# Differential attention: order of the score matmuls, the coefficient on another engine, splits and value tiles at other places

## What was changed

- The two 64-row matmuls of each bank are followed at once by map 1's full matmul of that bank; the signal that map 0's scores are complete comes after the last 64-row matmul of map 0.
- The coefficient of the difference is computed by GpSimd in one operation from VectorE's reciprocal of map 1's sum. VectorE takes that reciprocal ahead of the next maxima.
- The output of the values is no longer divided by map 0's sum; EPS times the square of that sum is added to the sum of squares instead.
- The split of head 1's queries stands before the loop, the others in iterations 4, 8, 10, 17 and 20 instead of 3, 5, 7, 11 and 13.
- Value tile 15 is computed in iteration 0, tiles 16 and 17 in iteration 1.

```diff
-SPLIT_AT = {1: (1, 0), 3: (1, 1), 5: (2, 0), 7: (2, 1), 11: (3, 0), 13: (3, 1)}
+SPLIT_AT = {4: (1, 1), 8: (2, 0), 10: (2, 1), 17: (3, 0), 20: (3, 1)}
...
+            def coefficient(u):
+
+                r = u % 3
+                pool.wait_ge(coef_ready, 2 * u + 1)
+                pool.tensor_scalar(coef[:, r:r + 1], rec[:, r:r + 1], sums[:, u, 0:1], nlam[:, 0:1], ALU.mult,
+                                   ALU.mult).then_inc(coef_ready, 1)
+
+            stack_queries(0)
+            stack_keys(0)
+            pool.wait_ge(small_in, 3)
+            for u in range(TILES):
+                coefficient(u)
+                if u == 2:
+                    stack_queries(1)
+                elif u in SPLIT_AT:
+                    hd, is_k = SPLIT_AT[u]
+                    (stack_keys if is_k else stack_queries)(hd)
...
                 pe.wait_ge(e_done, 2 * u)
                 for p in range(3):
                     mm = low_scores(u, 0, p, False)
+                    if p == 2:
+                        mm.then_inc(s_ready, 1)
                     low_scores(u, 1, p, True)
+                    mm = stacked_scores(u, 1, False, (p,))
                 mm.then_inc(s_ready, 1)
-                stacked_scores(u, 1, False).then_inc(s_ready, 1)
...
-            pe.wait_ge(v_ev, 15)
+            pe.wait_ge(v_ev, 13)
             for u in range(TILES + 3):
+                if u == 1:
+                    pe.wait_ge(v_ev, 15)
                 if u < TILES:
                     scores(u)
-                if u == 1:
-                    for n in range(15, 18):
-                        v_last(n)
+                if u == 0:
+                    v_last(15)
+                elif u == 1:
+                    v_last(16)
+                    v_last(17)
...
+                elif n == 12:
+                    qk_high(1, 0)
...
-                act.activation(tmp[:, 3, 0:P], ps[:, 7, 0:P], ACT.Square, scale=rec[:, u % 6, 0:1],
+                act.activation(tmp[:, 3, 0:P], ps[:, 7, 0:P], ACT.Square,
                                accum_out=ss[:, hd, t:t + 1]).then_inc(o_ss, 1)
...
-                act.activation(attended(hd, t), ps[:, 7, 0:P], ACT.Copy, scale=rec[:, u % 6, 0:1]).then_inc(o_done, 1)
+                act.activation(attended(hd, t), ps[:, 7, 0:P], ACT.Copy).then_inc(o_done, 1)
...
+            def add_floor(h0_, h1):
+
+                at = slice(h0_ * QT, h1 * QT)
+                dve.wait_ge(o_ss, 1 + h1 * QT)
+                link(dve.scalar_tensor_tensor(floor[:, at], sums[:, at, 0], P * EPS, sums[:, at, 0], ALU.mult, ALU.mult))
+                dve.tensor_tensor(ssf[:, at], ssf[:, at], floor[:, at], ALU.add).then_inc(o_floor, 1)
+
+            def reciprocal(u):
 
                 r = u % 3
                 dve.wait_ge(e_done, 2 * u + 2)
-                link(dve.reciprocal(rec[:, u % 6], sums[:, r]))
-                link(dve.scalar_tensor_tensor(coef[:, r:r + 1], sums[:, r, 0:1], nlam[:, 0:1],
-                                              rec[:, u % 6, 1:2], ALU.mult, ALU.mult))
-                dve.scalar_tensor_tensor(probs(u, 0), probs(u, 1), coef[:, r:r + 1], probs(u, 0), ALU.mult,
+                dve.reciprocal(rec[:, r:r + 1], sums[:, u, 1:2]).then_inc(coef_ready, 1)
+
+            def difference(u):
+
+                dve.wait_ge(coef_ready, 2 * u + 2)
+                dve.scalar_tensor_tensor(probs(u, 0), probs(u, 1), coef[:, u % 3:u % 3 + 1], probs(u, 0), ALU.mult,
                                          ALU.add).then_inc(pd_ready, 1)
...
             for u in range(TILES + 3):
+                if 1 <= u <= TILES:
+                    reciprocal(u - 1)
                 if u < TILES:
                     for m in range(2):
                         maxima(u, m)
```

More of the change, by code:

```diff
@@ L198, in build @@
             nmx = sb("nmx", [P, 2, 2], F32, s)
-            sums = sb("sums", [P, 3, 2], F32, s)
-            rec = sb("rec", [P, 6, 2], F32, s)
+            sums = sb("sums", [P, TILES, 2], F32, s)
+            floor = sb("floor", [P, TILES], F32, s)
+            rec = sb("rec", [P, 3], F32, s)
             coef = sb("coef", [P, 3], F32, s)
@@ L224, in build @@
         raw_used = [sem(f"raw_used{s}") for s in range(SLOTS)]
-        rl_in = sem("rl_in")
+        small_in = sem("small_in")
         rl_exp = sem("rl_exp")
@@ L290, in build @@
         outs = sem("outs")
-        lam_p = sem("lam_p")
         lam_e = sem("lam_e")
@@ L307, in build @@
         o_sd = sem("o_sd")
+        o_floor = sem("o_floor")
+        coef_ready = sem("coef_ready")
         o_rec = sem("o_rec")
@@ L767, in stack_keys @@
                     pool.dma_start(keys_of(hd)[to, m, LAT:UNIT], kcL[r, hd]).then_inc(qk_in, 16)
-            for hd in range(NH):
-                stack_queries(hd)
-                stack_keys(hd)
+            def coefficient(u):
[13 more added lines that the diff above has]
+                    (stack_keys if is_k else stack_queries)(hd)
             pool.wait_ge(o_rec, 1)
@@ L1111, in context_scores, with stacked_scores @@
                               tile_position=(m * DH, 0)).then_inc(s_ready, 1)
-            def stacked_scores(u, m, begin):
+            def stacked_scores(u, m, begin, spans=range(3)):
                 hd, q = u // QT, u % QT
-                for p in range(3):
+                for p in spans:
                     mm = pe.matmul(ps[:, 3 * m + p, 0:CH], queries(hd)[:, m, (q - 1) * P:q * P],
@@ L1536, in _ @@
             root_copy(0, 0)
-            act.wait_ge(rl_in, 1)
+            act.wait_ge(small_in, 1)
             act.activation(lnorm[:, 8:16], lnorm[:, 0:8], ACT.Exp).then_inc(rl_exp, 1)
@@ L1661, in _ @@
                     act.wait_ge(acst, N_ACST)
-                    act.wait_ge(lam_p, 1)
+                    act.wait_ge(small_in, 2)
                     act.activation(lams[:, 2:4], lams[:, 0:2], ACT.Exp).then_inc(lam_e, 1)
@@ L1677, in exps @@
                     act.activation(by_bank(probs(u, m)) if u % QT else probs(u, m), unit(u, m), ACT.Exp,
-                                   bias=nmx[:, u % 2, m:m + 1], accum_out=sums[:, u % 3, m:m + 1]).then_inc(e_done, 1)
+                                   bias=nmx[:, u % 2, m:m + 1], accum_out=sums[:, u, m:m + 1]).then_inc(e_done, 1)
             def out_squares(u):
@@ L1688, in out_squares @@
                     act.wait_ge(outs, 48)
-                act.activation(attended(hd, t), ps[:, 7, 0:P], ACT.Copy, scale=rec[:, u % 6, 0:1]).then_inc(o_done, 1)
+                act.activation(attended(hd, t), ps[:, 7, 0:P], ACT.Copy).then_inc(o_done, 1)
             def roots_of_outputs(h0_, h1):
-                act.wait_ge(o_ss, 1 + h1 * 9)
-                act.activation(ss[:, h0_:h1], ss[:, h0_:h1], ACT.Sqrt, bias=eps[:, 0:1], scale=1.0 / P).then_inc(o_sd, 1)
+                act.wait_ge(o_floor, h1 // NH + 1)
+                act.activation(ss[:, h0_:h1], ss[:, h0_:h1], ACT.Sqrt, scale=1.0 / P).then_inc(o_sd, 1)
             def mix_high(c, k):
@@ L1712, in _ @@
                 exps(u, 1)
-                if u == 1:
-                    for n in range(15, 18):
+                if u < 2:
+                    for n in ((15,), (16, 17))[u]:
                         v_evac(n)
@@ L2255, in _ @@
             link(dve.tensor_tensor(g1, g0, g1, ALU.min))
-            dve.tensor_copy(lnorm[:, 0:8], g1).then_inc(rl_in, 1)
+            dve.tensor_copy(lnorm[:, 0:8], g1).then_inc(small_in, 1)
             mod_add(0)
@@ L2400, in _ @@
             dve.tensor_tensor(kcL[:], kc[:], kcH[:].bitcast(F32), ALU.subtract).then_inc(qk_lo, 1)
+            qk_low(1, 0)
             dve.wait_ge(acst, N_ACST)
@@ L2404, in _ @@
                 link(dve.tensor_reduce(lams[:, j:j + 1], dl[:, 2 * j], AX.X, ALU.add))
-            dve.sem_inc(lam_p, 1)
+            dve.sem_inc(small_in, 1)
             dve.wait_ge(lam_e, 1)
             link(dve.tensor_tensor(nlam[:], lams[:, 3:4], lams[:, 2:3], ALU.subtract))
-            link(dve.tensor_scalar(nlam[:], nlam[:], -LAM_INIT, None, ALU.add))
+            dve.tensor_scalar(nlam[:], nlam[:], -LAM_INIT, None, ALU.add).then_inc(small_in, 1)
             def maxima(u, m):
@@ L2416, in maxima @@
                                   negate=True).then_inc(mx_ready, 1)
-            def difference(u):
+            def add_floor(h0_, h1):
[4 more added lines that the diff above has]
+            def reciprocal(u):
                 r = u % 3
                 dve.wait_ge(e_done, 2 * u + 2)
-                link(dve.reciprocal(rec[:, u % 6], sums[:, r]))
-                link(dve.scalar_tensor_tensor(coef[:, r:r + 1], sums[:, r, 0:1], nlam[:, 0:1],
-                                              rec[:, u % 6, 1:2], ALU.mult, ALU.mult))
-                dve.scalar_tensor_tensor(probs(u, 0), probs(u, 1), coef[:, r:r + 1], probs(u, 0), ALU.mult,
+                dve.reciprocal(rec[:, r:r + 1], sums[:, u, 1:2]).then_inc(coef_ready, 1)
+            def difference(u):
+                dve.wait_ge(coef_ready, 2 * u + 2)
```

(4 more changed lines are left out.)

## What the kernel has to compute

```python
def _rmsnorm(x, g):
    xf = x.astype(jnp.float32)
    y = xf * lax.rsqrt(jnp.mean(xf * xf, axis=-1, keepdims=True) + EPS)
    return (y * g.astype(jnp.float32)).astype(x.dtype)

def _diff_attention(q, k, v, lam):
    ...
    def block(qi):
        s = jnp.einsum('bqhmd,bkhmd->bhmqk', qi, k, preferred_element_type=jnp.float32) * scale
        p = jax.nn.softmax(s, axis=-1)
        pd = p[:, :, 0] - lam * p[:, :, 1]
        return jnp.einsum('bhqk,bkhv->bqhv', pd.astype(v.dtype), v)
    ...

def _layer(x, c, p, l, ctx):
    ...                                   # adaLN, first SwiGLU half step, w_in, RoPE
    lam = jnp.exp(jnp.sum(lp[0] * lp[1])) - jnp.exp(jnp.sum(lp[2] * lp[3])) + lam_init
    o = _diff_attention(q, k_all, v_all, lam)
    o = _rmsnorm(o, p['subln_g'][l]) * (1.0 - lam_init)
    rg, h_last = _rglru(xr, xg, p, l, h0)
    mix = jnp.concatenate([o.reshape(B, S, D_ATTN), rg], axis=-1) @ p['w_out'][l]
    ...                                   # second SwiGLU half step
```

## Baseline

| | before |
|---|---|
| median of 3 runs | 2250.62 us |
| profiled execution, its own time | 2247.88 us |
| its span | 2246.1 us |
| granted TensorE clock, mean | 0.991 |
| TensorE busy | 2166.9 us (96%) |
| VectorE busy | 1552.5 us (69%) |
| ScalarE busy | 834.0 us (37%) |
| GpSimd busy | 47.2 us (2%) |
| attention, first scores to last values | about 1131 to 1334 us of the span |

### One profiled run, no edit

One profiled execution on the slowest core, in us unless ns is written; L12 is line 12 of the kernel. 1 busy time (PEld: TensorE's weight loads), 2 busy tenths in 40 slices (PEclk: granted clock), 3 DMA queues, 4 the chain that ended last, 5 costly groups with the idle time before them and its releaser, 6 DMA issues.

```text
span 2246.1 us, 34066 instructions
## 1 busy us (share of the span) xinstructions
PE 2166.9 (96%) x13144; PEld 2103.6 (94%) x13144; DVE 1552.5 (69%) x2580; ACT 834.0 (37%) x1503; POOL 47.2 (2%) x79
## 2 busy tenths in 40 slices
PE   5999999999999999999989989999999999999997
PEld 4989999999999999899977879899999999999996
DVE  6977777777878775675768874686454547756556
ACT  5622232334212143655267762353232323411122
POOL 0000000000000000000011030000000000000000
PEclk8999999999999999999999999999999999999999
DMA  7333333244534304011134011132122223521312
GB/s 293 134 106 126 114 110 130 96 132 144 183 113 156 141 19 160 19 38 38 51 89 122 22 41 38 57 115 82 65 75 71 74 72 112 175 98 54 117 33 85
DMA packets 86133, 219.03 MB, mean 98 GB/s; under 512 B 10624, under 2 KB 38144, under 8 KB 86016
## 3 DMA queue, kind: packets, MB, share of 16 engines
q1 hardware_dynamic: 82176, 208.52, 27.4%
q0 software_dynamic: 3840, 8.92, 1.8%
HBM read 172.56 MB, written 35.92 MB: 93 GB/s over the span
## 4 chain that ended last, share of the span: by engine, by line
PE 89%; DVE 7%; ACT 2%; issue 1%; DMA 1%; SPq 0%; DVEq 0%; ACTq 0%
PE ps L786 16%; PE ps L788 16%; PE ps L787 16%; PE ps L861 9%; PE ps L862 9%; PE ps L863 9%; PE ps L1041 7%; PE ps L1172 2%; DVE sb_nmx L2415 1%; PE ps L1023 1%; PE ps L1117 1%; DMA sb_stage<-in_w_mod 1%; PE ps L1158 1%; PE ps L1125 1%; ACT sb_pr L1677 1%
## 5 line engine op out<-in xcount | busy, mean ns | idle before, releaser
L786 PE MATMUL ps<-sb_hH,sb_wH 128*128 128x384 f32 x1664 | 563.3, 339 | 8.0 <-DVE sb_wL L1906 3.7
L787 PE MATMUL ps<-sb_hL,sb_wH 128*128 128x384 f32 x1664 | 557.9, 335 | 0.0
L788 PE MATMUL ps<-sb_hH,sb_wL 128*128 128x384 f32 x1664 | 557.7, 335 | 0.0
L786 PEld LDWEIGHTS ps<-sb_hH,sb_wH 128*128 128x128 f32 x1664 | 313.9, 189 | 15.2 <-DVE sb_wL L1906 4.4
L787 PEld LDWEIGHTS ps<-sb_hL,sb_wH 128*128 128x128 f32 x1664 | 313.7, 188 | 1.2 <-issue 0.3
L788 PEld LDWEIGHTS ps<-sb_hH,sb_wL 128*128 128x128 f32 x1664 | 313.7, 189 | 0.0
L2180 DVE SCALAR_TENSOR_TENSOR sb_x<-ps,sb_mod,sb_x 128x384 f32<-128x384 f32 (+2 forms) x384 | 186.3, 514 | 172.7 <-PE ps L788 167.4
L861 PE MATMUL ps<-sb_hH,sb_wH 128*128 128x384 f32 x704 | 236.1, 335 | 4.2 <-DVE sb_tmp L2040 3.9
L862 PE MATMUL ps<-sb_hL,sb_wH 128*128 128x384 f32 x704 | 235.9, 335 | 0.0
L863 PE MATMUL ps<-sb_hH,sb_wL 128*128 128x384 f32 x704 | 235.8, 335 | 0.0
L1326 ACT ACTIVATE sb_wH<-sb_wide 128x512 fp32r<-128x512 f32 x176 | 110.9, 633 | 228.8 <-DVE sb_wide L1924 223.7
(11 more groups left out here) (256 smaller groups left out, 3871.8 us busy)
## 6 DMA issues: line engine op xcount, KB each, us to landing
sb_raw<-in_w_gate SPq DMA_DIRECT2D x56, 512.0 KB, 3.6
sb_raw<-in_w_up SPq DMA_DIRECT2D x56, 512.0 KB, 3.5
sb_raw<-in_w_mod SPq DMA_DIRECT2D x56, 512.0 KB, 3.5
hidden<-sb_tmp SPq DMA_DIRECT2D x132, 192.0 KB, 2.1
sb_hid_raw<-hidden SPq DMA_DIRECT2D x40, 576.0 KB, 6.2
sb_raw<-in_w_dn SPq DMA_DIRECT2D x80, 256.0 KB, 2.7
sb_stage<-in_w_mod SPq DMA_DIRECT2D x4, 2048.0 KB, 15.7
sb_raw<-in_w_in SPq DMA_DIRECT2D x16, 512.0 KB, 3.6
```

The lines of the kernel that those rows point to most:

```text
L786: pe.matmul(o, wH, xH, start=begin, stop=False)
L787: pe.matmul(o, wH, xL, start=False, stop=False)
L788: return pe.matmul(o, wL, xH, start=False, stop=end)
```

## Forecast, written ahead of the run

In tiles without a split, VectorE, TensorE and a loop through PSUM were taken to meet near 4.98 us. The terms 10 - 2.5 - 2 were summed to 5 us more: 2255 us, range 2239 to 2270.

## Measured

Run time went up by 1.9%.

The changed kernel takes 2289.36 us (median of 4 runs, 2286.31 to 2296.19) against 2249.42 us before: a ratio of 1.0186, 95% interval 1.0153 to 1.0218. It is about 40 us slower. The ratio leaves out one slow execution of the kernel before (2699.86 us), which the median of 2249.42 us includes.

The account below looks back on a forecast made before the run.

Parts of the forecast that it names:

- the price of the changes of shape: TensorE ahead of map 0's maxima: two full matmuls 0.35 us, about 0.7 us with four more switches; 0.25 to 0.6 us taken per unsplit tile.
- the coefficient on GpSimd: Loop tiles: GpSimd's coefficient hides behind the maxima, and VectorE loses 0.22 us a tile.
- The prediction's rival: Unsplit and split tiles: every switch stalls the array over 0.25 us, each of 32 tiles grows 1.4 us, 2296 us; chance 0.03.
- the loop: Tiles without a split: a loop through PSUM, map 1's exponential, 64-row matmuls, next maxima, near 4.98 us, which grows.
- the tiles with a split: VectorE has the longer path there, so the lost 0.22 us and the missing split pay: about 2.5 us less.
- the gains of the rest: Split tiles about 2.5 us less; at the start, idle time around the context tile is filled, about 2 us less.

## Afterwards

### Why the prediction was wrong

The prediction was 2255 us with a range of 2239 to 2270 us; the kernel took 2289.36 us. It was right that map 0's scores would come late and lengthen the tiles; the price of the changes of shape was far too low, and it was wrong that the coefficient on GpSimd would cost nothing.

**The main cause.** The alternation of 64-row pairs with full matmuls costs about 40 us. Put alone into the kernel before it gave 2287.67 us (ratio 1.0185); with it alone taken out of the changed kernel the time was 2249.58 us (1.0007). Every change of shape stalls the array by about 0.20 us: a lone matmul or a lone pair takes 0.37 us to the next start, where matmuls of one shape follow each other in 0.17 to 0.18 us. Two changes a tile became six, map 0's maxima began 1.98 us after the first pair instead of 0.83 us, and the period of a tile without a split (one in which no queries or keys are split into halves) rose by the whole difference, from 4.97 to 6.12 us.

This agrees with the Trainium skill, "TensorEngine Tiling (Array Packing)", Key Properties, which states that changing the tiling mode, not just the tile, drains TensorE. The Trainium skill, "TensorE: Matmul & The Clock Gate", "Single matmul latency", gives (398 + N) / 2.4 ns for a single bf16 matmul at full clock, an estimate of 326 ns for 384 columns; the trace, whose matmuls it lists as f32, has 370 ns from one lone matmul to the next start, weight load included, and the measurement decides.

**The failed step: the price of the changes of shape ahead of map 0's maxima.** The prediction reckoned 0.35 us for the two full matmuls that now stand ahead of map 0's last pair and about 0.7 us with four more changes of shape, so 0.09 us for each; it took off some slack and used 0.25 to 0.6 us a tile. A change costs 0.20 us: four make 0.80 us, with the two matmuls 1.15 us a tile. Of slack there was hardly any. Four orders show it (in the second each pair is replaced by one full matmul):

| order | tile without a split | first pair to the maxima | kernel |
|---|---|---|---|
| three pairs, then map 1's matmuls | 4.97 us | 0.83 us | 2249.58 us |
| alternating, all matmuls full | 5.19 us | 1.13 us | 2257.6 us |
| three pairs, then two full, then the signal | 5.52 us | 1.37 us | 2266.89 us |
| alternating pairs and full matmuls | 6.12 us | 1.98 us | 2289.36 us |

With two full matmuls ahead of the signal and no change of shape at all a tile takes 0.22 us more: 0.30 us of delay, of which the missing change ahead of map 0's last three matmuls gives 0.10 us back (0.60 us instead of 0.70 us). With one change among them it takes 0.55 us more (0.37 + 0.17 = 0.54 us of delay), which the range used still holds. With all four it takes 1.15 us more. The five starts from the first pair to the last span 1.49 us, four times 0.37 us, and the maxima follow 0.49 us later, as they did before. The prediction's rival, in which every change costs more than 0.25 us and the time is 2296 us, came nearer than its forecast.

That the delay went into the period in full has a reason in the loop. The prediction drew it through map 1's exponential; in the changed kernel the chain that ends last goes from the maxima to VectorE's copy of transposed blocks, to TensorE's next transposes and scores, and back to the maxima. With the pairs together TensorE's own work fills the 4.97 us of a tile, and the loop is as long (5.52 us less the 0.54 us of the late signal). VectorE then idles 0.49 us before its maxima, so its lighter work shortens nothing, and every delay of map 0's scores counts.

**A term that was missing: the clock.** Twice TensorE's clock fell to 1.2 GHz inside the loop, after waits of 2.31 and 1.35 us. Six tiles there took 8 us more than their neighbours. The kernel before has two shorter falls early in the loop, the one with the pairs together none. That the longer waits brought the falls was not tested by itself, and waits of 1.35 us passed without a fall in other tiles. The 26 or so tiles without a split at 1.15 us make 30 us and the clock 8 us, 38 us together. With the alternation put alone into the kernel before, 221.85 us passed from the first maxima to the last instead of 184.51 us, 37 us more, with the end unchanged; the changed kernel needed 217.58 us there and the one with the pairs together 177.53 us.

**Half right: the tiles with a split.** VectorE's longer path was to hide the delay there and the saved 0.22 us to show. The delay was hidden, 6.19 us before and 6.12 us after, but the saving came out as 0.07 us: in such a tile VectorE now idled 0.50 us for the late scores.

**Half right: the gains of the rest.** The prediction gave the other changes 4.5 us (2.5 from VectorE's lighter tiles and the split taken out, 2 at the start). With the alternation removed, the kernel reached its last maxima 7 us sooner after its first than before, but gained nothing in all: its first maxima came 3.5 us later, of which part varies between executions, and its end took 7.2 us longer. The sentence that GpSimd's coefficient hides behind the maxima looked only at the tile. All 36 coefficients stand ahead of GpSimd's normalization of the attended tiles in its program, so the normalization started 6 us after the last maxima began instead of 11 us ahead of them; TensorE waited 4.3 us for it and then ran at half clock from 1325 to 1330 us. The same waits, 4.0 us, stand in the changed kernel. With the coefficient on VectorE (0.26 us a tile) and the pairs together the kernel took 2243.49 us against 2247.6 us before, 4.1 us less. So the gain had about the forecast size in sum and was given back behind the loop; its two parts were not measured apart.

### What to carry to other kernels

Count the changes of array shape in a TensorE stream, and price a lone matmul from the trace as a block's whole length less its even spacings (0.73 us less two of 0.17 us is 0.39 us here, and 0.37 us was measured), never as the block's average of 0.24 us. Then ask what waits for the last matmul before the signal: where one engine's reading of the scores frees PSUM for another's next matmuls, the two form a loop, and a delay in it goes into the period even when both engines have idle time (0.54 us of delay gave 0.55 us a tile here). The chain of work that ends last names the members of the loop. An operation moved to an idle engine is not free if work needed at the end of the loop stands behind it in that engine's program.

### What the runs showed of the hardware

- Pairs of 64-row matmuls alternating with full ones: 0.37 us from start to start at the granted clock of 1.00, and 0.61 to 0.62 us at 0.50 (starts at 1149.21, 1149.83 and 1150.44 in the changed kernel); full matmuls of 384 columns in a row on alternating banks: 0.17 to 0.18 us. Between shapes no weight load starts ahead of its matmul.
- In the changed kernel the granted clock stood at 0.50 from 1150 to 1155 us although the records have TensorE busy for 4.85 of these 5 us; just before, at 1147.95, it had waited 2.31 us.
- The coefficient's operation, on one value for each partition, takes 0.34 us on GpSimd and 0.26 us on VectorE.
